# Sparse decode rows in four pieces of keys on column tiles, sparse prompt logits from split f32r parts, query rotation on GpSimd, and a new order in attention

**Trace summary.** How to read it: one execution, slowest core, us unless ns; L and a number is a source line. 1 busy time by engine, 2 the same in 40 slices (tenths; PEclk the granted TensorE clock), 3 DMA queues, 4 the chain that set the end, 5 groups by cost and what they waited for, 6 DMA issues and landing times.

```text
span 396.6 us, 7300 instructions; the slowest of 8 cores (392.7 to 396.6 us)
## 1 busy us (share of the span) xinstructions
PE 381.7 (96%) x2971; PEld 346.7 (87%) x2971; DVE 192.7 (49%) x628; ACT 111.3 (28%) x207; POOL 33.6 (8%) x30
## 2 busy tenths in 40 slices
PE   8999999999999999998989999999999999999993
PEld 7898786699999999985656668999999999999992
DVE  2650410499999999996566576255100000001116
ACT  3632023473232232326424465114100000200003
POOL 0000021089421000000000000000000000000000
PEclk9999999999999999999889999999999999999997
DMA  7999051300961144179503740499999998881001
GB/s 167 336 259 277 14 166 36 112 3 3 318 217 61 53 124 164 56 231 316 177 0 131 296 159 3 162 302 319 339 338 333 307 363 288 259 289 48 2 1 55
DMA packets 20704, 70.22 MB, mean 177 GB/s; under 512 B 3352, under 2 KB 4504, under 8 KB 20416
## 3 DMA queue, kind: packets, MB, share of 16 engines
q1 hardware_dynamic: 20640, 69.70, 54.9%
q10 hardware_dynamic: 32, 0.07, 0.1%
HBM read 63.39 MB, written 6.37 MB: 176 GB/s over the span
## 4 chain that ended last, share of the span: by engine, by line
PE 90%; DVE 3%; DMA 2%; ACT 2%; issue 1%; SPq 1%; DVEq 0%
PE pp L1149 34%; PE pp L839 11%; PE pp L840 10%; PE pp L841 10%; PE pp L858 5%; PE pp L993 4%; PE pp L1039 4%; PE pp L1075 3%; DMA x_raw<-in_xT 2%; PE pp L916 1%; PE pp L885 1%; PE pp L1165 1%; ACT probs L700 1%; DVE probs L1447 1%; PE pp L869 1%
## 5 line engine op out<-in xcount | busy, mean ns | idle before, releaser
L839 PE MATMUL pp<-x_hi,w_hi 128*128 128x352 f32 (+1 forms) x264 | 88.5, 335 | 1.4 <-DVE x_lo L1262 0.8
L841 PE MATMUL pp<-x_hi,w_lo 128*128 128x352 f32 (+1 forms) x264 | 85.3, 323 | 0.0
L840 PE MATMUL pp<-x_lo,w_hi 128*128 128x352 f32 (+1 forms) x264 | 85.3, 323 | 0.0
L1149 PE MATMUL pp<-hT,w 128*128 128x132 f32 x512 | 58.1, 276 | 0.0
L1149 PEld LDWEIGHTS pp<-hT,w 128*128 128x128 f32 x512 | 57.8, 190 | 0.0
L839 PEld LDWEIGHTS pp<-x_hi,w_hi 128*128 128x128 f32 (+1 forms) x264 | 48.6, 184 | 9.5 <-issue 6.0
L840 PEld LDWEIGHTS pp<-x_lo,w_hi 128*128 128x128 f32 (+1 forms) x264 | 48.9, 185 | 0.5
L841 PEld LDWEIGHTS pp<-x_hi,w_lo 128*128 128x128 f32 (+1 forms) x264 | 48.7, 184 | 0.5
L1339 DVE TENSOR_SCALAR_CACHE_REDUCE rank<-score,cand 128x1024 f32<-128x1024 f32 x33 | 42.1, 1275 | 0.0
L1622 DVE TENSOR_TENSOR acts<-silu,pp 128x132 f32<-128x132 f32 x19 | 5.6, 293 | 61.6 <-PE pp L1149 61.6
L1149 PE MATMUL pp<-acts,w 128*128 128x132 f32 x308 | 35.0, 276 | 0.0
(11 more groups left out here) (236 smaller groups left out, 506.4 us busy)
## 6 DMA issues: line engine op xcount, KB each, us to landing
w<-in_w_late SPq DMA_DIRECT2D x43, 512.0 KB, 10.4
w_raw<-in_w_in SPq DMA_DIRECT2D x17, 512.0 KB, 5.8
w<-in_w_down SPq DMA_DIRECT2D x14, 512.0 KB, 4.8
w_raw<-in_w_late SPq DMA_DIRECT2D x9, 512.0 KB, 8.6
x_raw<-in_xT SPq DMA_DIRECT2D x7, 528.0 KB, 10.7
w<-in_w_down SPq DMA_DIRECT2D x7, 384.0 KB, 4.3
out_fkT<-fox_kT SPq DMA_DIRECT2D x4, 528.0 KB, 10.3
out_fvT<-vT SPq DMA_DIRECT2D x4, 528.0 KB, 3.9
```

The source lines that it names most:

```text
L839: nc.tensor.matmul(out, hi[:, k, 0:cols], x_hi[:, k, rows], start=k == 0, stop=False)
L840: nc.tensor.matmul(out, hi[:, k, 0:cols], x_lo[:, k, rows], start=False, stop=False)
L841: mm = nc.tensor.matmul(out, lo[:, k, 0:cols], x_hi[:, k, rows], start=False, stop=k == KD - 1)
L1149: mm = nc.tensor.matmul(out, w_2[slot_2(j)][:, k - k0, :], right_k, start=start and k == k0, stop=stop and k == k1 - 1)
```

**Timings so far.**

| what | value |
|---|---|
| time, median of 3 (lowest, highest) | 398.51 us (397.48, 399.45) |
| the profiled execution: its time, its span | 398.54 us, 396.6 us |
| spans of the 8 cores | 392.7 to 396.6 us |
| mean granted TensorE clock of the cores | 0.986 (the slowest) to 0.998 (the fastest) |
| busy, slowest core: PE, DVE, ACT, POOL | 381.7 (96%), 192.7 (49%), 111.3 (28%), 33.6 us (8%) |
| chain that ended last, by engine | PE 90%, DVE 3%, DMA 2%, ACT 2% |
| of it the 792 f32r products of 128x352 (L839 to L841) | 31% |
| of it the FFN and output products (L1149) | 34% |
| PE busy in attention, 172 to 247 us | 69.65 of 75 us, granted clock 0.95 |
| PE busy in 185 to 200, 200 to 215, 230 to 247 us | 13.12, 12.54, 16.86 us |

**Task.**

```python
def gathered_attention(q, k, v, idx, valid):          # dsa
    ...
    s = jnp.einsum('bqhgd,bqnhd->bqhgn', qg, ks).astype(jnp.float32) * Dh ** -0.5
    s = jnp.where(valid[:, :, None, None, :], s, -jnp.inf)
    p = jax.nn.softmax(s, axis=-1).astype(v.dtype)
    return jnp.einsum('bqhgn,bqnhd->bqhgd', p, vs).reshape(B, Q, H * Dh)
...
    dsa_q = partial_rope(dq.reshape(B, S, DSA_HEADS, HEAD_DIM), c4, s4)
...
    mix = jnp.concatenate([fox_o, dsa_o], axis=-1) @ w_out[l]
    yp = post_sublayers(yp, mix, ln1_g[l], ln1_b[l], w_gate[l], w_up[l], w_down[l], ln2_g[l], ln2_b[l])
```

**Modification.**

- The decode rows of dsa: the 1024 cached keys are cut in four pieces of 256, and the 32 query rows are multiplied with the four pieces on four 32-column tiles, into one PSUM bank as 128x288 in place of 32x1056 (the new keys are in the last 32 columns, masked out but for piece 0). Mask, maximum, exp and transposes have this shape, and the product with the values runs as four tiles. GpSimd combines the maxima and sums of the pieces (with an exp on ScalarE and a reciprocal on VectorE), and the combined factors scale the rows.
- The prompt logits of dsa: three f32r products of high and low parts replace one f32 product. ScalarE makes the high parts and GpSimd the low ones.
- The rotation of the dsa queries and the low parts of the running sums go from VectorE to GpSimd.
- The order of the steps on TensorE, VectorE and ScalarE is written out anew, and the output banks of the groups are chosen anew, with waits that follow a list of users of banks 4 and 7.

```diff
+USERS = {4: [("unit", "dq0"), ("rotary", 0), ("logits", FOX_S), ("turn", FOX_S), ("logits", DSA_S), ("group", 4), ("group", 5), ("pick", FOX_S), ("pick", DSA_S), ("group", 8)],
+         7: [("unit", "dq3"), ("rotary", 0), ("group", 0), ("group", 1), ("group", 2), ("group", 3), ("group", 6), ("group", 7)]}
...
-        banks = [7, 7, 4, 7, 7, 4, 7, 7, 4, 0]
+        banks = [7, 7, 7, 7, 4, 4, 7, 7, 4, 0]
...
+            def split_dk():
+                ...
+                nc.scalar.copy(dk_hi[:, :], dkT[:, 0:SEQ]).then_inc(key_hi_done, 1)
+            def split_dq():
+                act.wait_ge(dq_ready, 1)
+                nc.scalar.copy(dq_hi[:, :, :], dq_raw[:, :, 0:OP]).then_inc(dq_hi_done, 1)
...
@ GpSimd
+            for n, to in enumerate((32, 96)):
+                ...
+                nc.gpsimd.tensor_tensor(sums_parts[to:to + HEADS, :], gate[gates, 0:SEQ], f32(sums_parts[gates, :]), ALU.subtract)\
+                    .then_inc(sums_lo_done, 1)
...
+            pool.wait_ge(dq_out, 2)
+            nc.gpsimd.tensor_tensor(dq_raw[:, :, :], dq_raw[:, :, :], rows_cos, ALU.mult).then_inc(dq_step, 1)
+            nc.gpsimd.tensor_tensor(dq_turn[:, :, :], dq_turn[:, :, :], rows_sin, ALU.mult).then_inc(dq_step, 1)
+            nc.gpsimd.tensor_tensor(dq_raw[:, :, :], dq_raw[:, :, :], dq_turn[:, :, :], ALU.add).then_inc(dq_step, 1)
...
+            nc.gpsimd.tensor_tensor(dk_lo[:, :], dkT[:, 0:SEQ], f32(dk_hi[:, :]), ALU.subtract).then_inc(key_lo_done, 1)
+            nc.gpsimd.tensor_tensor(dq_lo[:, :, :], dq_raw[:, :, 0:OP], f32(dq_hi[:, :, :]), ALU.subtract).then_inc(dq_lo_done, 1)
...
+            pool.wait_ge(exp_done, DSA_S + 1)
+            ... four copies of maxima and sums, the lowest, the differences -> cuts_apart
+            pool.wait_ge(cuts_weighed, 1)
+            ... shares, their sum -> cuts_summed
+            pool.wait_ge(cuts_inverted, 1)
+            ... factors, four copies -> cuts_scaled
@ TensorE
 qk_pair, dsa
+                    for c in range(2):
+                        ks = slice(c * 512, (c + 1) * 512)
+                        for t, (q_part, key_part) in enumerate(((dq_hi, dk_hi), (dq_lo, dk_hi), (dq_hi, dk_lo))):
+                            for half in range(2):
+                                part = slice(half * HD, (half + 1) * HD)
+                                mm = nc.tensor.matmul(logits_of(n + half)[:, ks], q_part[part, h // 2, :], key_part[part, ks], start=t == 0, stop=t == 2)
...
+            def qk_dsa_s():
+                ...
+                for new in range(2):
+                    for cut in range(CUTS):
+                        tile = slice(cut * SAMPLE_ROWS, (cut + 1) * SAMPLE_ROWS)
+                        ...
+                        mm = nc.tensor.matmul(pp[tile, 4, cols], dq_s[:, :, :, :].rearrange("p j g r -> p (j g r)"), ks, start=True, stop=True)
...
 weigh, dsa_s
-                        e = eT[4][:, 0:3, :].rearrange("p b n -> p (b n)")[0:rows, b * SAMPLE_ROWS:(b + 1) * SAMPLE_ROWS]
-                        mm = nc.tensor.matmul(pp[0:SAMPLE_ROWS, bank, 0:P], e, v, start=b == 0, stop=b == KB)
+                        part, cut = divmod(b, CUTS)
+                        tile = slice(cut * SAMPLE_ROWS, (cut + 1) * SAMPLE_ROWS)
+                        e = eT[4][0:rows, part, tile]
+                        mm = nc.tensor.matmul(pp[tile, bank, 0:P], e, v, start=part == 0, stop=b == KB or part == CUT // P - 1 and cut > 0)
...
 the order
             qk(2)
             turn(0)
+            queries("dq3")
+            turn(1)
+            qk(4)
+            turn(2)
             rotate_queries()
-            turn(1)
-            turn(2)
-            qk(4)
             turn(3)
             weigh(0)
             turn(4)
             qk(6)
             turn(5)
+            qk(7)
+            turn(6)
             weigh(1)
-            turn(6)
-            qk(7)
+            qk(9)
+            turn(7)
             weigh(2)
...
@ VectorE
-            def rotate_queries():
-                ...
+            softmax_max(5)
+            turned_out(4)
+            softmax_max(6)
+            turned_out(5)
+            finish(0)
...
+            softmax_max(14)
+            invert_cuts()
+            turned_out(12)
+            softmax_max(15)
...
@ ScalarE
+            exp(13)
+            weigh_cuts()
+            turned_out(12)
+            exp(14)
```

More of the change, by code:

```diff
@@ L392, in pairs_until, with wait_bank @@
             return sum(1 for m in range(n + 1) if not is_sample(m))
-        banks = [7, 7, 4, 7, 7, 4, 7, 7, 4, 0]
-        def before_there(q, bank):
-            return max((i + 1 for i in range(q) if banks[i] == bank), default=0)
+        banks = [7, 7, 7, 7, 4, 4, 7, 7, 4, 0]
+        def wait_bank(eng, bank, me):
+            at_me = USERS[bank].index(me)
+            if at_me == 0:
+                return
+            kind, n = USERS[bank][at_me - 1]
+            if kind == "unit":
+                eng.wait_ge(unit_out, U[n] + 1)
+            elif kind == "rotary":
+                eng.wait_ge(dq_out, 2)
+            elif kind == "group":
+                eng.wait_ge(finished, n + 1)
+            elif kind == "pick":
+                eng.wait_ge(sample_mixed, 1 + (n == DSA_S))
+            elif kind == "turn":
+                eng.wait_ge(eT_second, n + 1)
+            elif kind == "logits":
+                eng.wait_ge(biased, n + 1)
         x_chunks = d["xT"]
@@ L521, in _ @@
             sp.wait_ge(mask_stored, 16)
-            for h in range(HEADS):
-                sp.dma_start(mask_s[h * OS:(h + 1) * OS, :], d["mask_s"]).then_inc(mask_s_loaded, 16)
+            sp.wait_ge(mask_rest_set, 1)
+            for cut in range(CUTS):
+                for cols, keys in ((slice(0, CUT), slice(cut * CUT, (cut + 1) * CUT)), (slice(CUT, CUT + NEW), slice(PAST, KEYS_S)))[:1 + (cut == 0)]:
+                    of_row = d["mask_s"][:, keys].unsqueeze(0).broadcast_to((HEADS, OS, cols.stop - cols.start))
+                    sp.dma_start(mask_s[cut * SAMPLE_ROWS:(cut + 1) * SAMPLE_ROWS, cols], of_row).then_inc(mask_s_loaded, 16)
             for j in range(UNITS_2):
@@ L715, in sums_out, with turned_queries_out @@
                 act.wait_ge(pv_done, q + 1)
-                act.wait_ge(finished, q)
+                pairs = [i for i in range(q) if len(GROUPS[i]) == 2]
+                if pairs:
+                    act.wait_ge(finished, pairs[-1] + 1)
                 nc.scalar.copy(inv_rows[:, :], pp[:, banks[q], P:2 * P]).then_inc(inv_out, 1)
+            def turned_queries_out():
+                act.wait_ge(dq_turned, 1)
+                for half, bank in enumerate((4, 7)):
+                    nc.scalar.copy(dq_turn[:, 2 * half:2 * half + 2, :].rearrange("p a n -> p (a n)"), pp[:, bank, 0:2 * OWN]).then_inc(dq_out, 1)
@@ L721, in _ @@
             exp(1)
             queries_out("dq2")
+            turned_out(0)
+            exp(2)
+            turned_out(1)
+            exp(3)
             queries_out("dq3")
[L724 to L735, removed]
@@ L736, in _ @@
-            sums_out(len(GROUPS) - 1)
+            turned_out(2)
+            turned_queries_out()
+            turned_out(3)
+            exp(4)
+            exp(5)
+            turned_out(4)
+            split_dq()
+            split_dk()
+            exp(6)
+            turned_out(5)
+            sums_out(0)
+            turned_out(6)
+            exp(7)
+            sums_out(1)
+            exp(8)
+            turned_out(7)
+            sums_out(2)
+            exp(9)
+            turned_out(8)
@@ new lines, in _ @@
+            exp(10)
+            turned_out(9)
+            exp(11)
+            turned_out(10)
+            exp(12)
+            sums_out(4)
+            turned_out(11)
+            exp(13)
+            weigh_cuts()
+            turned_out(12)
+            exp(14)
+            turned_out(13)
+            sums_out(5)
+            exp(15)
+            turned_out(14)
+            turned_out(15)
+            exp(16)
+            turned_out(16)
+            exp(17)
+            sums_out(7)
+            turned_out(17)
@@ L813, in _ @@
                 split_low(s)
+            pool.wait_ge(lo_done, len(SPLIT) - 3)
+            pool.wait_ge(sums_hi_done, 2)
+            pool.wait_ge(scanned, 1)
+            for n, to in enumerate((32, 96)):
+                if n:
+                    pool.wait_ge(sums_lo_done, n)
+                nc.gpsimd.tensor_tensor(sums_parts[to:to + HEADS, :], gate[gates, 0:SEQ], f32(sums_parts[gates, :]), ALU.subtract)\
+                    .then_inc(sums_lo_done, 1)
+            pool.wait_ge(sums_lo_done, 2)
+            for s in range(2):
+                pool.wait_ge(v_stored[s], 16 * len(VALUES[s::2]))
+            pool.wait_ge(v_turned, 3 * len(VALUES))
+            nc.gpsimd.memset(mask_s[:, CUT:CUT + NEW], -BIG).then_inc(mask_rest_set, 1)
             pool.wait_ge(bias_s_loaded, 16 * HEADS)
@@ L816, in _ @@
```

(179 more changed lines are left out.)

105 lines of the change are left out of this document (62 added, 43 removed).

**Effect.** The kernel now needs 1.7% less time.

| | before | after |
|---|---|---|
| time, median of 10 runs | 398.48 us | 391.88 us |
| ratio of the times, 95% interval | | 0.9825 (0.9809 to 0.9842) |
| the profiled execution: its time, its span | 398.54 us, 396.6 us | 391.08 us, 389.3 us |
| spans of the 8 cores | 392.7 to 396.6 us | 386.1 to 389.3 us |
| busy, slowest core: PE, DVE, ACT, POOL | 381.7, 192.7, 111.3, 33.6 us | 374.5, 186.2, 112.9, 51.4 us |

The change made the kernel 7 us faster, 1.75% by the ratio of the times (6.6 us by the medians). Each median is over all ten executions, of which one before (457.8 us) and two after (428.6 and 453.9 us) were slow ones at a lower granted clock, while the ratio is over the others. The time falls in the range of the prediction, but 3.4 us above the predicted 388.5 us.

What follows compares the result with a forecast made beforehand. TensorE was taken to bound attention. From 398.5 us, 5.1 us for work, 3.5 us for waits and 2.5 us for clock came off and 1 us of new waits was added: 388.4 us, predicted as 388.5 us, range 385 to 393.5 us.

Steps and rivals of the forecast that it cites:

- Work: TensorE in attention: decode logits 1.4 us less, value product 1.4, transposes 0.3, four dsa pairs 0.5 each; together 5.1 us less.
- Old waits: TensorE's waits of 1.77 and 1.97 us for evictions in attention go, by a projection unit and GpSimd's rotation: about 3.5 us less.
- New waits: Dsa pairs in attention: with VectorE's 5.2 us beside TensorE's 5.8 us, small new waits cost about 1 us in all.
- Clock: TensorE behind both old waits: the lower clock costs 1.65 us twice; without the waits most of it, 2.5 us, comes back.
- The way to the other side: GpSimd's chains hold ScalarE and VectorE, TensorE idles some 8 us twice and its clock falls: 400 us; slower given 0.06.

**Why the prediction was right, and where it missed.**

The main cause of the 7 us is that TensorE, which bounds attention, has 4.0 us less to do, and that the rotation of the queries no longer stands in VectorE's order ahead of an eviction, 3 us. Both were measured alone: giving TensorE its old work back in the changed kernel cost 3.4 us (395.29 against 391.88 us; 3.9 us by the ratios to the kernel before), and moving nothing but the rotation to GpSimd in the kernel before gained 3.0 us (395.78 against 398.73 us). The rest of the new order removed one wait of 1.8 us and made another of 2.5 us. It came out even: with TensorE's old work the new order took 0.9924 of the time before, and the old order with the rotation moved took 0.9921.

| term | forecast | measured |
|---|---|---|
| TensorE's work | 5.1 us less | 4.0 us less (traces); 3.4 to 4.4 us (runs) |
| waits of TensorE, without the new one | 3.5 us less | 4.5 us less (5.2 to 0.7 us) |
| the new wait | small ones, 1 us more | one, 2.5 us more |
| clock, slowest core | 2.5 us back | 3.3 us back, 1.6 us lost anew |
| time | 388.5 us | 391.9 us |

On the slowest cores of the two traces work, waits (4.5 - 2.5) and clock (3.3 - 1.6) add up to 4.0 + 2.0 + 1.7 = 7.7 us; attention started 0.8 us later there, which leaves 6.9 us of the 7.3 us between the spans (396.6 and 389.3 us).

That the time fell inside the forecast range of 385 to 393.5 us is in part luck. The forecast took 1.1 us too much for the work and 1.0 us too little for the old waits, which cancel. So do 0.8 us more that came back from the clock and the 0.8 us later start. What is left of the miss is the new wait with the lower clock behind it: 4.1 us, where 1 us was forecast.

**Work: right in kind, too large by a fifth.** The forecast gave the sparse decode products on four column tiles about a quarter of their time. That holds only for the long part, the 1024 cached keys (1.74 to 0.45 us). The decode logits went from 1.89 to 0.63 us, a factor of 3.0, since the new keys are a second short product on each tile (their 0.18 us, 208.46 to 208.64, are not cut); the product with the values went from 2.27 to 0.90 us. Three small transposes in place of nine gave 0.14 us, not 0.3. Of packing small outputs on column tiles the Trainium skill (TensorE: Matmul & The Clock Gate, Why this matters for your kernels) says that three tiles of 32 columns gave 2.38 times the speed; the factor of 3.0 on four tiles here is of that kind. The largest miss of the term is the sparse prompt logits, three f32r products in place of one f32 product: six steps of 0.23 us a pair of heads were counted, but the first and the last of the six hold TensorE for 0.35 and 0.33 us until what follows starts, so that a pair costs 1.60 us and not 1.4. The forecast also wrote the gain of a pair, 1.99 less 1.4 us, as 0.5 us where its own numbers give 0.6; the f32 form holds TensorE for 1.92 us from start to start, so the gain is 0.32 us.

**Old waits: right.** Two waits of TensorE for evictions, 1.77 and 1.97 us, were to go. Both are gone. The rotation on GpSimd is what removed the second: moved alone it left 0.21 us of it. The first is gone where a projection unit now stands between the first transposes; the trace shows it, but no run moved that unit alone. Two waits of 0.5 us for an exp went as well, and one of 0.5 us for a maximum came.

**New waits: this is the step that failed.** Small new waits, about 1 us in all, were forecast from the sum of VectorE's work beside TensorE's, 5.2 beside 5.8 us for a pair of sparse heads. TensorE did take 5.7 us for such a pair (218.35 to 224.09), yet the wait that came has nothing to do with that sum. It comes from one 0.17 us copy, of the fox decode rows out of bank 4, which the new order puts behind a scaling of 0.35 us, two maxima of 1.2 us and an eviction of 0.7 us, while TensorE's next product into the same bank stands ahead of everything else it has to do. On every core TensorE idled 2.48 us. The two orders show it without any run: on TensorE the two picks (the small products that put the finished decode rows in their place, in bank 4) stand one product group and one set of transposes apart, on VectorE the copy between them stands after `softmax_max(17)`. With that copy alone moved up the kernel took 386.4 us, 2 us under the forecast.

**Clock: right for the old waits, missed for the new one.** Over the two stretches of 15 us behind the old waits the granted clock was 0.89 on the slowest core, and it is 1.00 over both now: 1.65 us each, 3.3 us where 2.5 us was forecast. Behind the new wait six of eight cores fell to the lower level (1.2 GHz in place of 2.4). The stretch from the pick to the next pair's products takes 5.05 us on the slowest core (231.31 to 236.36) and 3.44 us on core 5, which kept its clock (229.77 to 233.21) and whose rows are these:

```profile
229.77 0.37 PE L1257 MATMUL pp<-const_second,sample_masked 128*128 128x16 f32 x2 [2.48 <-DVE mixT L1669]
230.07 1.97 PE L1245 MATMUL pp<-eT,dsa_v 128*64 128x128 f32 x32
```

With the sparse logits in f32 again the slowest core took 6.30 us for it (231.91 to 238.21), 2.9 us lost. Wait and clock together explain most of the 5.5 us that the early copy gained: the time is that of the slowest of eight cores, which is one of those that lost most. In five other executions of the changed kernel, of 391.9 to 392.2 us, the slowest core had a mean clock of 0.983, lower than the 0.991 of the profiled one (391.08 us), as in the run that lost 2.9 us; how much of this fell behind the wait is not shown, as they have no trace.

**The way to the other side did not happen.** The feared case, 400 us, was that GpSimd's chains of steps hold the other engines up. GpSimd's splits were done 2.6 us early, and its small steps for the pieces, 0.2 to 0.35 us each, ended at 222.8 us, 5 us before VectorE needed them at 227.85 us.

**What to carry to other kernels.**

When an order is rewritten, go through every bank that several steps share and write beside each step the releasing instruction and its place in its own engine's list: a copy of 0.17 us can hold the engine that bounds the stage, and sums of busy time do not show it. Here a wait on TensorE cost up to twice its length, since the slowest of eight cores counts: removing 1.97 us gained 3.0 us, removing 2.48 us gained 5.5 us (4.9 us with TensorE's old work). Work taken off the bounding engine counted about in full, with and without the wait, so a short product on one column tile (32 rows against 1056 keys) is worth splitting even at the price of fifteen small steps on an idle engine.

**What the runs showed of the hardware.**

- The same wait at the same place lowers the clock on some cores and not on others. After 2.48 us of idle, with the same instructions around it in the changed kernel, six of eight cores fell and two did not (granted clock 0.86 and 1.00 over 228 to 240 us); with TensorE's old work back, four of eight. After the waits of 1.77 and 1.97 us in the kernel before it was three and four of eight. It changes with the execution as well: core 5 had a mean clock of 0.995 in the profiled execution of the changed kernel and 0.983 in another. The Trainium skill (TensorE: Matmul & The Clock Gate, What's actually happening) says that the activity window is free-running, so that one kernel pays differently from run to run; the cores here agree with that.
- A small VectorE operation ran 2.6 times as long beside GpSimd. The scaling of the identity by a row sum takes 0.29 us, and this one, begun while GpSimd's low part of the queries (199.44 to 200.71 us) was running, took 0.77 us and ended 0.09 us after it:

```profile
200.03 0.77 DVE L1636 TENSOR_SCALAR inv_diag<-const_first,rinv 128x128 f32<-128x128 f32 x1
```

  On all eight cores it took 0.74 to 0.78 us, and with the splits left out it took 0.29 us on all eight, so the subtraction on GpSimd is the cause. The Trainium skill (SBUF — State Buffer, SBUF: two separate sides) says that GpSimd shares a port pair with those VectorE operations that run in a two-port mode or read two SBUF inputs, and that whichever starts first holds the pair for its whole instruction. This row agrees, at a cost of 0.5 us that no wait of TensorE shows; in which mode the scaling runs, the trace doesn't say.
- The same subtraction of 8x1024 elements, the low part of the running sums, takes GpSimd 2.39 us and took VectorE 1.22 us. On GpSimd it was done at 146.7 us, over 25 us ahead of its first use on TensorE at 173.84 us.
